# A gated attention and mLSTM layer on eight cores: the stages after attention run without barriers, and each engine's step in the mLSTM stands in another order

### Which function is being tuned?

```python
h = rms_norm(x, norm_mix_g)
da_q, da_k, da_v, ml_q, ml_k, ml_v, ml_if, ml_o, mg = split(h @ w_in)
a = diff_attention(da_q, da_k, da_v, ...)           # causal, ALiBi, 8 heads
qk = silu(causal_conv(concat(ml_q, ml_k)))          # width 4
m = mlstm(q, k, ml_v, i, f, ml_o, ml_norm_g)        # 4 heads, causal, chunkwise
g_a, g_m = split(sigmoid(mg + b_merge))
x = x + (g_a * (a @ w_branch_a) + g_m * (m @ w_branch_m)) @ w_out
x = x + square(relu(rms_norm(x, norm_mlp_g) @ w_ff1)) @ w_ff2
return rms_norm(x, norm_final_g)                    # x is (4, 4096, 1024)
```

### Which lines change?

In the mLSTM `LEAD` goes from 6 to 7, and ScalarE, VectorE and TensorE do the same work in another order. ScalarE's `out` and TensorE's `stage_c` come one step later, ScalarE's `tanh` and VectorE's `silu` two groups behind the convolution and not one. The waits are changed to match.

```diff
-            if j >= 3:
-                e.wait_ge(m_o.h, j - 2)
+            if j >= 4:
+                e.wait_ge(m_o.h, j - 3)
...
-            if j:
-                stage_c(j - 1)
+            if j >= 2:
+                stage_c(j - 2)
```

```diff
 def attn_pool(e):
...
+        e.wait_ge(t_pj.h, NTH[(7, 'v', 7)] + 1)
+        load_wm(e, 0)
+        load_wm(e, 1)
...
 def merge_pool(e):
...
+            if dc == 7:
+                e.wait_ge(c_mm.h, 112)
+                wout_ld[0].on(e.dma_start(out=Wout[0], in_=wsq(w_o, 0, 512)), 16)
...
+                if it == 4:
+                    wout_ld[1].on(e.dma_start(out=Wout[1], in_=wsq(w_o, 512, 512)), 16)
...
 def merge_pe(e):
...
+                if it == 1:
+                    post2_pe(e, 31, None)
+                    e.wait_ge(t_oc.h, 96)
...
+    def outp_sp(e):
...
+        e.wait_ge(c_mm.h, 126)
+        for t in range(NPAIR):
+            if t >= 4:
+                e.wait_ge(o_x1.h, 2 * (t - 4) + 2)
+            x2_ld[t % 4].on(e.dma_start(out=x1[:, t, :], in_=xown[t, 0]), 16)
...
+    def outp_pool(e):
+        e.wait_ge(c_mm.h, 128)
+        load_wf(e, 0)
+        for t in range(NPAIR):
+            e.wait_ge(o_sq.h, t + 1)
+            c = p_self.on(e.tensor_scalar(out=scw[:, 4 * t + 1:4 * t + 2], in0=scw[:, 4 * t:4 * t + 1], scalar1=1.0 / D,
+                                          scalar2=EPS, op0=ALU.mult, op1=ALU.add))
+            e.wait_ge(p_self.h, c)
+            o_rs.on(e.tensor_tensor(out=scw[:, 4 * t + 2:4 * t + 3], in0=scw[:, 4 * t + 1:4 * t + 2], in1=mhalf, op=ALU.pow))
+            if t == 7:
+                load_wf(e, 1)
...
 def outp_dve(e):
...
+                o_x1.on(e.tensor_tensor(out=x1[:, t, half * 512:(half + 1) * 512], in0=bank(2 * (t % 2) + half),
+                                        in1=x1[:, t, half * 512:(half + 1) * 512], op=ALU.add))
+                if half == 0 and t:
+                    scaled(t - 1)
...
 def mlp_pe(e):
...
-            e.wait_ge(f_sq.h, 32 * (g + 1))
...
+                if j % 8 == 0:
+                    e.wait_ge(f_sq.h, 32 * g + 29 + j // 8)
...
-    phase_end([t_at, t_ab, t_e, t_av, t_tr, v_self, a_self, t_rs, t_oc, t_sq])
...
-    phase_end([c_mg, c_t, c_sg, c_mm])
...
-    phase_end([o_cpv, o_cpa, o_hm, o_tr, o_rs, o_x1, a_self, x2_ld[0], x2_ld[1], gA_ld, gB_ld])
```

More of the change, by code:

```diff
@@ L766, in mlstm_dve @@
             scale(j)
+            for n in range(cum(j - 4), cum(j - 3)):
+                silu(n)
+            if j:
+                tokens(j - 1)
+            for n in range(cum(j - 2), cum(j - 1)):
+                conv(n)
         tokens(63)
@@ L775, in emit @@
     QTb = TA.take([128, S // 2], BF16)
+    TW = TA.off
+    WS = [TA.take([128, 8, 128], BF16) for _ in range(8)]
+    Wd = [WS[0:3], WS[3:6]]
+    TB = TA.off
     Pb = [TA.take([128, 2, 512], BF16) for _ in range(3)]
     maskb = TA.take([128, 2, 128], BF16)
[L778 removed]
     Oe = TA.take([128, 8, 129], F32)
@@ L1191, in outp_pe @@
[L1191 to L1203, removed]
-        for t in range(NPAIR):
-            for half in range(2):
-                if t >= 2:
-                    e.wait_ge(o_x1.h, 2 * (t - 2) + half + 1)
-                for kc in range(8):
-                    ins = e.matmul(bank(2 * (t % 2) + half), lhsT=mgT[:, kc, t * 128:(t + 1) * 128],
-                                   rhs=Wout[:, kc, half * 512:(half + 1) * 512], start=(kc == 0), stop=(kc == 7))
-                o_mm.on(ins)
-            if t:
-                tr(t - 1)
-        tr(NPAIR - 1)
@@ new lines, in tr_pe, with outp_pe @@
+    def tr_pe(e, t):
+        e.wait_ge(o_hm.h, t + 1)
+        if t >= 2 and t % 2 == 0:
+            e.wait_ge(o_cpv.h, t // 2)
+        if t >= 2 and t % 2 == 1:
+            e.wait_ge(o_cpa.h, t // 2)
+        for kc in range(8):
+            ins = e.transpose(out=bankb(4 + t % 2)[:, kc * 128:(kc + 1) * 128],
+                              in_=hmb[t % 3][:, kc * 128:(kc + 1) * 128], identity=identb)
+        o_tr.on(ins)
+    def outp_pe(e):
+        for t in range(NPAIR):
+            if t == 0:
+                e.wait_ge(c_t.h, 62)
+            if t % 4 == 0:
+                e.wait_ge(c_mg.h, 29 + t // 4)
+            for half in range(2):
+                if t == 0:
+                    e.wait_ge(wout_ld[half].h, 16)
+                if t >= 2:
+                    e.wait_ge(o_x1.h, 2 * (t - 2) + half + 1)
+                for kc in range(8):
+                    ins = e.matmul(bank(2 * (t % 2) + half), lhsT=mgT[:, kc, t * 128:(t + 1) * 128],
+                                   rhs=Wout[half][:, kc, :], start=(kc == 0), stop=(kc == 7))
+                o_mm.on(ins)
+            if t == 1:
+                e.wait_ge(c_t.h, 64)
+            if t >= 2:
+                tr_pe(e, t - 2)
@@ new lines, in outp_act, with cp @@
+    def outp_act(e):
+        def cp(t):
+            if t >= 0 and t % 2:
+                e.wait_ge(o_tr.h, t + 1)
+                o_cpa.on(e.copy(out=hmT[:, :, t * 128:(t + 1) * 128], in_=bankb(4 + t % 2).rearrange("p (k t) -> p k t", k=8)))
+        for t in range(NPAIR):
+            e.wait_ge(o_x1.h, 2 * t + 2)
+            if t:
+                e.wait_ge(o_sq.h, t)
+            o_sq.on(e.activation(out=junk4, in_=x1[:, t, :], func=AF.Square, accum_out=scw[:, 4 * t:4 * t + 1]))
+            cp(t - 2)
+        cp(NPAIR - 2)
+        cp(NPAIR - 1)
```

285 lines of the change are left out of this document (132 added, 153 removed).

### What does the profiler show before the change?

One profiled execution on the slowest core, in us unless ns is written; L12 is line 12 of the kernel. 1 busy time (PEld: TensorE's weight loads), 2 busy tenths in 40 slices (PEclk: granted clock), 3 DMA queues, 4 the chain that ended last, 5 costly groups with the idle time before them and its releaser, 6 DMA issues.

```text
span 2271.3 us, 45877 instructions; the slowest of 8 cores (2249.9 to 2271.3 us)
## 1 busy us (share of the span) xinstructions
PE 1972.0 (87%) x15842; PEld 1231.2 (54%) x15842; DVE 931.2 (41%) x1849; ACT 1019.0 (45%) x1705; POOL 493.1 (22%) x766
## 2 busy tenths in 40 slices
PE   3688889974999999999999999699958599999996
PEld 3566667652666666666667666244424244444442
DVE  4776666654444444444444442212215112121215
ACT  4655555540666666666666667111114221212133
POOL 5534444441010000000000000233210232323230
PEclk9999998887999999999999999799979799999999
DMA  9600320003010110101010000444333622222002
GB/s 241 145 2 2 30 20 11 2 2 40 2 16 2 16 14 4 16 2 16 2 16 2 2 2 2 37 40 41 32 84 111 120 38 38 38 38 38 1 29 121
DMA packets 98813, 80.17 MB, mean 35 GB/s; under 512 B 71352, under 2 KB 80440, under 8 KB 98584
## 3 DMA queue, kind: packets, MB, share of 16 engines
q0 software_dynamic: 87824, 40.33, 15.1%
q1 hardware_dynamic: 10768, 36.91, 5.0%
HBM read 109.15 MB, written 8.39 MB: 52 GB/s over the span
## 4 chain that ended last, share of the span: by engine, by line
PE 62%; DVE 16%; issue 9%; ACT 5%; DMA 5%; POOL 2%; DVEq 1%; ACTq 0%; SPq 0%; POOLq 0%
PE psum L1331 10%; PE psum L1137 10%; PE psum L1320 10%; PE psum L900 9%; PE psum L919 9%; PE psum L940 4%; PE psum L932 4%; DVE big L684 2%; PE psum L1209 2%; ACT big L992 1%; DMA big<-w_in 1%; DMA big<-xl 1%; DVE big L1030 1%; PE psum L513 1%; PE psum L903 1%
## 5 line engine op out<-in xcount | busy, mean ns | idle before, releaser
L992 ACT ACTIVATE big<-psum 128x1024 bf16<-128x1024 f32 (+3 forms) x640 | 550.9, 895 | 283.4 <-PE psum L903 154.1
L900 PE MATMUL psum<-big 128*128 128x512 bf16 (+3 forms) x1280 | 353.8, 347 | 35.8 <-ACT big L992 27.7
L919 PE MATMUL psum<-big 128*128 128x129 bf16 x4352 | 351.6, 220 | 1.0 <-DVE big L1015 0.6
L919 PEld LDWEIGHTS psum<-big 128*128 128x128 bf16 x4352 | 288.2, 98 | 105.6 <-issue 3.4
L1320 PE MATMUL psum<-big 128*128 128x512 bf16 x1024 | 223.0, 381 | 20.2 <-DMA big<-w 20.2
L1331 PE MATMUL psum<-big 128*128 128x512 bf16 x1024 | 225.1, 381 | 17.5 <-POOL big L1304 8.8
L1137 PE MATMUL psum<-big 128*128 128x512 bf16 x1024 | 226.4, 383 | 12.4 <-DMA big<-w_in 12.4
L1360 DVE TENSOR_TENSOR big<-psum,big 128x512 f32<-128x512 f32 x128 | 87.0, 689 | 356.7 <-PE psum L1331 356.7
L1342 ACT ACTIVATE big<-psum 128x512 f32<-128x512 f32 x128 | 76.4, 597 | 338.8 <-PE psum L1320 334.8
L940 PE MATMUL psum<-big 128*128 128x512 bf16 x768 | 183.0, 381 | 32.2 <-DMA big<-w_in 30.8
L1320 PEld LDWEIGHTS psum<-big 128*128 128x128 bf16 x1024 | 100.4, 98 | 142.0 <-issue 22.3
(11 more groups left out here) (154 smaller groups left out, 2517.2 us busy)
## 6 DMA issues: line engine op xcount, KB each, us to landing
big<-xl SPq DMA_DIRECT2D x48, 512.0 KB, 8.6
big<-w POOLq DMA_DIRECT2D x8, 2048.0 KB, 13.9
big<-w_in POOLq DMA_DIRECT2D x48, 256.0 KB, 5.8
out<-big SPq DMA_DIRECT2D x16, 512.0 KB, 2.6
big<-w_in POOLq DMA_DIRECT2D x8, 512.0 KB, 14.7
big<-vb SPq DMA_DIRECT2D x5, 512.0 KB, 6.3
big<-w_a POOLq DMA_DIRECT2D x8, 256.0 KB, 6.3
big<-w_m POOLq DMA_DIRECT2D x8, 256.0 KB, 6.9
```

The costliest lines, as they stand in the source:

```text
L900: ins = e.matmul(bk[:, c0:512], lhsT=KTx[:, i * 128:(i + 1) * 128], rhs=QTx[:, m * 512 + c0:(m + 1) * 512], start=True, stop=True)
L919: ins = e.matmul(oreg(a, u), lhsT=Pb[T % 3][:, a, u * 128:(u + 1) * 128], rhs=Vg[:, i, 0:129], start=(i == 0 and (u == 0 or (u == 3 and a ...
L992: t_e.on(e.activation(out=Pb[T % 3][:, :, c0:512], in_=psum[:, 2 * (T % 2):2 * (T % 2) + 2, c0:512], func=AF.Exp, scale=0.125))
```

### What were the times without the change?

| | us |
|---|---|
| median of the runs shown | 2269.94 |
| profiled execution, its own time | 2272.42 |
| its span on the slowest core (core 3) | 2271.3 |
| spans of the eight cores | 2249.9 to 2271.3 |
| TensorE busy | 1972.0 |
| ScalarE busy | 1019.0 |
| VectorE busy | 931.2 |

### Did it help?

Run time went down by 5.0%.

The changed kernel takes 2156.6 us where the kernel before took 2270: ratio 0.950, 95% interval 0.947 to 0.953, faster. Of the forecast gain of 149 us it has 113. The profiled execution took 2156.66 us, its span on the slowest core, now core 6, is 2155.5 (2145.9 to 2155.5 over the cores). Two of its four executions took 2365 and 2426 us, with the four cores of one die at a mean granted clock of 0.81 to 0.85, and one of the kernel before's four took 2474: all times here leave such executions out.

What follows compares the result with a forecast made beforehand. TensorE bounds the merge; a 6.20 us ring through VectorE and ScalarE bounds the mLSTM. Tail 95 us and mLSTM 54 us off the 2271.3 us span gave 2122, with 1.1 and 2.5 adjusted 2121 us; range 2100 to 2165.

Steps and rivals of the forecast that it cites:

- The likeliest stretch: Whole kernel: the forecast without any rival, 2105 to 2135 us around 2121, given 55%.
- The second rival: mLSTM: engines disturb each other more than rings tell, or silu is held off; half the gain goes, 2148 us; 10%.
- Merge and its joints: Attention to merge 24.5 us less, weights asked for early; merge to output projection 22.8 us less, W_out loaded in halves.
- Output projection: Scaling one tile behind, root on GpSimd: 4.36 us a tile, 35.8 us less up to the MLP's start.
- The ring: Output projection and last phase: add, square, GpSimd's scale and power, scaling, next add; 4.36 us a tile.
- MLP: Second half of each group no longer waits for the last square, 8.7 us; last phase at 4.36 a tile, 3 us.
- The mLSTM's regular step: mLSTM: with the convolution after VectorE's other work, two steps take 9.87 us, so about 4.93 each.
- The stop at the heads' starts: First step of each head: second projected group waits for that step's convolution; 4 x 4.9 = 20 us lost.
- The first rival: mLSTM: granted clock of 0.82 makes a step 5.78 us; 2143 us for 26 steps, 2175 for all 64; 25%.
- The third: Tail: x late beside 2 MB of W_1 and GpSimd's power held off, 6 + 14 us, 2141 us; 6%.
- The fourth: Merge and MLP at a clock of 0.81 take 153 us more, mLSTM gains nothing; slower, 2328 us; 4%.

Runs made afterwards that it cites:

- the first-step kernel: Against the changed kernel: VectorE's convolution put first again only in the step of each head where TensorE projects two groups; 2161.2 us, 0.952 of the kernel before.
- the filled kernel: Against the changed kernel: 56 and 72 unread matmuls of 128 columns on TensorE in each head's two stops, waits kept; 2143.3 us, 0.946 of the kernel before.
- the kernel that mends both steps: Against the changed kernel: VectorE's convolution first again in each head's two-group step and the next; 2119.4 us, 0.936 of the kernel before.

### Why was the prediction right in sign and range, and where it failed?

2156.6 us lies in the range of 2100 to 2165, and that is luck. The likeliest stretch, 2105 to 2135, was missed by 21 us, and the stretch above it stood in the forecast for a granted clock of 0.81, which did not come in the profiled execution. What came is a second stop and the half clock behind both. The second rival is near it in size, half of the mLSTM's gain, but not in mechanism.

- **Merge and its joints** (24.5 and 22.8): right, 46.9 together. The second attention closing hid beside the merge's first tile, W_out was there, and x landed in time: the first add waited 1.03 us for it, the next two 0.97 and 1.10 for TensorE.
- **Output projection** (35.8): 32.7. The ring was named and sized, 4.36 against 4.40; left out was that the last transposes wait 2.07 us twice and that 3.4 us at half clock follow.
- **MLP** (8.7 and 3): 11.9 together. The wait for the squares measured 8.9 when put back. The last phase runs at 4.40 a tile, so 16 x 0.09 = 1.4 us and not 3. The 1.6 us that are left are not taken apart, so the sum is better than its terms.
- **The mLSTM's regular step** (4.93): right. The 55 steps other than the long ones take 4.89 us on average (L530 to L530, core 6), and the wait for the tap has shrunk to 3.2 us in all.
- **The stop at the heads' starts** failed: "TensorE stands there, and the next step starts 9.87 and not 4.93 later: 4 x 4.9 = 20 us". I saw the second group of the double step wait for the convolution at the end of that step. I did not carry the count on: in the next step VectorE has two convolutions, and TensorE's group needs the first of them, again at that step's end. And I priced the stop at the full clock. Measured: 14 us in the second head and not 4.9, of which 10 are two stops and 4 the half clock. (This head took 92.9; 16 regular steps are 16 x 4.93 = 78.9.) The first stop alone was sized well: with the half clock filled away, its step is 9.79 us (L530 at 207.32 and 217.11), and I had 9.87. In all four heads it is 33 us too little. The mLSTM missed by 30: the stretch from its last step to attention's first exponential took 57.2 us and not 61.2, which gave 4 back, the regular steps gave 2, and the first step came 4.4 us later than before and not 2.3.
- **The first rival**, the clock of 0.81 in the mLSTM: it did not come in the profiled execution of the changed kernel. Its price was right: where it came (the first-step kernel, below), a regular step is mostly 5.83 us; I had 5.78.
- **The second rival** (mutual disturbance or silu): 4 us at most and not 27. **The third** (x late, power at 1.44): x was not late, the power stayed at 0.55. **The fourth** (0.81 in the dense tail): merge and MLP ran at 1.00.

### What carries over to other kernels?

When work is moved to the end of a step, go through the steps that are not regular, where a counter jumps by two, and through the one after, and count who needs what. A stop of TensorE can cost its own length and then a stretch at half clock, as those of 3.54 and 4.80 us did; price both. A ring through three engines can be opened by moving one instruction behind the next one's start (here the scaling behind both adds), and that is seen from the same sum that sizes the ring.

### What was not expected of the hardware?

With the first of the two steps mended, four cores fell to a clock of 0.81 in the mLSTM: two of one die and two of the other. Windows of 225 to 311 us, core 0 and then core 4:

```profile
225.00:311.00 86.00, 79.14 (x673) 61.59 (x672) 70.50 (x193) 53.02 (x142) 44.17 (x100) 0.96 0.17 19
...
225.00:311.00 86.00, 83.98 (x631) 64.19 (x628) 64.64 (x180) 52.31 (x136) 38.08 (x90) 0.81 0.08 11
```

Core 4 did 631 matmuls in the time in which core 0 did 673, and now that costs time, where it was hidden before. The Trainium skill (TensorE: Matmul & The Clock Gate, "Seeing it yourself") has all of a die fall to 13/16 once three of its cores run dense matmuls. The profiled executions differ on both counts: in this one only cores in pairs fell, their neighbours on the same die kept 0.96 and more; and in the merge of the changed kernel all eight cores show 1.00, with TensorE busy 208.8 to 210 of 210 us (1396 to 1606). The clock of 0.81 also came in the profiled execution of the filled kernel, on cores 6 and 7 for some 250 us, and in that of the kernel before, on cores 2 and 3 for 159. Why it came there, and not in the kernel that mends both steps, stays open.
